# A decoder layer on one core: a second buffer for raw FFN weights, reordered sums, and five low parts of activation rows made by VectorE

## The edit

- A second raw buffer, at the place of down-weight buffers that are not yet in use. Gate strips from unit 2 on go there, up strips and the first gate strip stay in the old one. SP's loop loads gate strip f+1 when unit 2f's low parts are made and up strip f+1 when unit 2f+1's are. Two waits stand ahead of SP's loop, since the new buffer lies over the projection's data. The order of the down stage's raw buffers is turned and one wait added there.
- GpSimd's order in the projection stage: slot_mix(5), (7) and (8) each move ahead of a group of sums. H_sums starts its first two differences earlier.
- For odd p VectorE does save(p-1) ahead of residual(p), and low_right and high_right go between the halves of residual and norms. The save of the first P1 goes between the halves of the last norms, and `NEXT` for the second half moves up in `FIRST_ORDER`.
- The low parts of B11, B22, T1, T2 and T3 go from GpSimd to VectorE. B21, T4 and the difference between them stay on GpSimd, which waits for T3's low part first.

```diff
-        raw_gu = rw(2 * KD, P)
+        raw_gus = [rw(2 * KD, P), Region(stage_at + len(SPILLED) * HALF)(2 * KD, P)]
...
-        d_raw = [kp(v) for v in d_extra + d_near[2:4] + d_side]
+        d_raw = [kp(v) for v in [d_extra[2], d_extra[0], d_extra[1]] + d_near[2:4] + d_side]
...
-        dl_loaded, gu_loaded = weight_loaded[0:NR], weight_loaded[NR]
+        dl_loaded, gu_loaded = weight_loaded[0:NR], [weight_loaded[NR], w_pool_loaded]
...
-                       ("P1", 1), ("P2", 1), ("NEXT", 0), ("P6", 1), ("P7", 1), ("P5", 1), ("P3", 1), ("NEXT", 1), ("P4", 1)]
+                       ("P1", 1), ("P2", 1), ("NEXT", 0), ("NEXT", 1), ("P6", 1), ("P7", 1), ("P5", 1), ("P3", 1), ("P4", 1)]
...
-            def load_gu(f, w):
+            def load_gu(f, w, late=False):
+
+                x = 1 if w == 0 and late else 0
                 for h in range(2):
-                    sp.dma_start(raw_gu[:, h * KD:(h + 1) * KD, :], w_v[w][:, :, bass.ds(f * P + h * KF * P, P)]).then_inc(gu_loaded, 16)
+                    sp.dma_start(raw_gus[x][:, h * KD:(h + 1) * KD, :], w_v[w][:, :, bass.ds(f * P + h * KF * P, P)]).then_inc(gu_loaded[x], 16)
...
+            sp.wait_ge(mix_ready, TILES)
+            sp.wait_ge(x1_done, TILES)
...
             with sp.Fori(0, KF - 1) as f:
+                sp.wait_ge(w_low, f * 14 + 7)
+                load_gu(f + 1, 0, True)
                 sp.wait_ge(w_low, f * 14 + 14)
-                load_gu(f + 1, 0)
-                sp.wait_ge(w_low, f * 14 + 21)
                 load_gu(f + 1, 1)
                 spill_three(f)
                 spill(f, "T4", 8)
...
             for i, (s, kh, m) in enumerate(d_load):
+                if i == 1:
+                    sp.wait_ge(w_low, 14 * KF - 7)
...
-                pool.wait_ge(h2_ready, g * 4 + 2)
+                pool.wait_ge(h2_ready, g * 4 + 1)
+                pool.wait_ge(h2_read, 2 * g + 1)
                 nc.gpsimd.tensor_tensor(b11, b12, b11, ALU.subtract).then_inc(h2_sums, 1)
                 pool.wait_ge(h2_sums, g * 4 + 1)
                 nc.gpsimd.tensor_tensor(b12, b22, b12, ALU.subtract).then_inc(h2_sums, 1)
                 pool.wait_ge(h2_sums, g * 4 + 2)
+                pool.wait_ge(h2_ready, g * 4 + 2)
                 nc.gpsimd.tensor_tensor(b22, b22, b11, ALU.subtract).then_inc(h2_sums, 1)
...
             def t4(f):
+                pool.wait_ge(a_low, f * 8 + (A0 + 5))
+                pool.sem_inc(pool_due, 1)
                 low(f, "B21", saved["21"], 6)
...
-            w_sum(0)
+            w_sum(0, raw_qs[0])
+            slot_mix(5)
             h_sums(1)
-            slot_mix(5)
             slot_mix(6)
+            slot_mix(7)
             h_sums(2)
-            slot_mix(7)
-            w_sum(1)
             slot_mix(8)
+            w_sum(1, raw_qs[0])
             h_sums(3)
             h_sums(4)
             def up(f, last=False):
                 if not last:
-                    w_sum(2 * f + 2)
-                low(f, "B11", saved["11"], 1)
-                low(f, "B22", saved["22"], 2)
-                low(f, "T1", gated["12"], 3)
-                low(f, "T2", gated["22"], 4)
-                low(f, "T3", saved["11"], 5)
+                    w_sum(2 * f + 2, raw_qs[1])
                 if last:
                     t4(f)
                     low(f, "T4", saved["21"], 7)
             def gate(f):
                 t4(f - 1)
-                w_sum(2 * f + 1)
+                w_sum(2 * f + 1, raw_qs[0])
                 low(f - 1, "T4", saved["21"], 7)
...
-            def norms(p):
+            def norms(p, between=None):
                 s, n = p % 2, rows_of(tile_at(p))
                 act.wait_ge(o_done, p + 3)
                 rms(wide(s, n), s, n, xn[s][0:n, :], lambda i: stat[0:n, 4 * s + i:4 * s + i + 1], o_std, step, "eps_ws")
+                if between is not None:
+                    between()
                 act.wait_ge(x1_done, p + 1)
...
+                    raw_q = raw_qs[0 if w or isinstance(u, int) and u == 0 else 1]
                     if name == "A11":
-                        act.wait_ge(gu_loaded, u * 32 + 48)
+                        if isinstance(u, int) and u == 0:
+                            act.wait_ge(gu_loaded[0], 48)
+                        elif w:
+                            act.wait_ge(gu_loaded[0], u * 16 + 64)
+                        else:
+                            act.wait_ge(gu_loaded[1], u * 16 + 16)
...
-                norms(p)
+                if p == TILES - 1:
+                    norms(p, lambda: (act.wait_ge(p1_done, 1), save_1(0, 0, 0)))
+                elif p % 2 == 0:
+                    norms(p)
+                else:
+                    norms(p, lambda: high_right(p // 2))
                 if p % 2 == 0:
                     high_left(p // 2)
-                else:
-                    high_right(p // 2)
...
-            act.wait_ge(p1_done, 1)
-            save_1(0, 0, 0)
+            save_u(0, 0, "P6", 0)
             w_highs(1, 1, W_OPS[6:7])
-            save_u(0, 0, "P6", 0)
             save_u(0, 0, "P5", 0)
...
-            def residual(p):
+            def residual(p, between=None):
...
+                if between is not None:
+                    between()
                 dve.wait_ge(res_loaded[s], 16 * (p // 2 + 1) + RES0[s])
...
-                residual(p)
                 if p % 2 == 0:
+                    residual(p)
                     dve.wait_ge(h2_ready, p * 2)
-                save(p - 1)
+                    save(p - 1)
+                else:
+                    save(p - 1)
+                    residual(p, lambda: low_right(p // 2))
                 normed(p)
                 if p % 2 == 0:
                     low_left(p // 2)
-                else:
-                    low_right(p // 2)
...
+            def low(f, name, src, n):
+
+                dve.wait_ge(a_high, f * 7 + n)
...
+                nc.vector.tensor_tensor(row, src, high_row, ALU.subtract).then_inc(a_low, 1)
...
                 a_of(f, "22", c22_taken, f * 3 + 2, u * 2 + 2)
+                low(f, "B11", saved["11"], 1)
                 if not last:
...
                 nc.vector.tensor_tensor(gated["22"], saved["22"], gated["12"], ALU.subtract).then_inc(a_ready, 1)
+                low(f, "B22", saved["22"], 2)
+                low(f, "T1", gated["12"], 3)
                 dve.wait_ge(a_ready, f * 6 + 4)
-                dve.wait_ge(a_low, f * 8 + (A0 + 1))
                 nc.vector.tensor_tensor(saved["11"], gated["22"], saved["11"], ALU.subtract).then_inc(a_ready, 1)
                 if not last:
                     w_lows(u + 1, 0, W_OPS[5:7])
-                else:
+                low(f, "T2", gated["22"], 4)
+                low(f, "T3", saved["11"], 5)
+                if last:
```

30 lines of the change are left out of this document (18 added, 12 removed).

## The program it belongs to

```
x1 = x + rms_norm(mix @ w_out, g_post_mix)
h  = rms_norm(x1, g_pre_ffn)
a  = silu(h @ w_gate) * (h @ w_up)
y  = x1 + rms_norm(a @ w_down, g_post_ffn)
```

## Where the time went without the edit

| | us |
|---|---|
| median of 3 runs | 1531.13 (1528.35 to 1534.47) |
| the profiled execution | 1528.94 |
| its span | 1527.1 |
| TensorE busy | 1374.7 |
| VectorE busy | 914.0 |
| GpSimd busy | 679.0 |
| ScalarE busy | 669.3 |

### Profiler output for the unedited kernel

The page is one execution under the profiler, slowest core; times in us unless marked ns, Lnnn a source line. Parts: engine busy times, 40 slices in busy tenths (PEclk is TensorE's granted clock), DMA queues, the critical chain, the costliest instruction groups (busy, mean ns, idle before and its releaser), DMA issues.

```text
span 1527.1 us, 29368 instructions
## 1 busy us (share of the span) xinstructions
PE 1374.7 (90%) x11340; PEld 931.5 (61%) x11340; DVE 914.0 (60%) x1537; ACT 669.3 (44%) x1499; POOL 679.0 (44%) x609
## 2 busy tenths in 40 slices
PE   6499997887999879997978999999999999999996
PEld 4245543544444436564434777787777887888885
DVE  5687784685778736665556455556655655334343
ACT  5232324556667636664334344444444444321122
POOL 3233422686567620002353355455555553261423
PEclk9799997988999999998989999999999999999998
DMA  9556643000000076773321122222222225995733
GB/s 369 212 197 227 230 150 120 1 1 1 1 1 2 1 285 231 304 240 110 103 83 57 27 85 84 84 84 66 73 79 84 84 69 153 289 289 164 233 137 118
DMA packets 142712, 195.82 MB, mean 128 GB/s; under 512 B 5163, under 2 KB 121359, under 8 KB 139975
## 3 DMA queue, kind: packets, MB, share of 16 engines
q1 hardware_dynamic: 131039, 127.36, 27.0%
q0 software_dynamic: 11520, 67.11, 11.8%
q10 hardware_dynamic: 56, 0.01, 0.0%
HBM read 168.12 MB, written 30.75 MB: 130 GB/s over the span
## 4 chain that ended last, share of the span: by engine, by line
PE 28%; DVE 10%; DMA 9%; issue 7%; ACT 6%; POOL 2%; DVEq 1%; SPq 1%; ACTq 0%
PE psum L1963 17%; PE psum L1940 5%; DVE arena L2378 4%; DMA arena<-in_w_up 4%; DMA arena<-in_cache_kv_sel,sel_idx 3%; DMA arena<-in_w_gate 3%; DVE arena L2420 2%; ACT arena L2142 2%; PE psum L1220 1%; PE psum L1232 1%; PE psum L1258 1%; ACT arena L2177 1%; DVE arena L2426 1%; PE psum L1280 1%; ACT arena L2101 1%
## 5 line engine op out<-in xcount | busy, mean ns | idle before, releaser
L1963 PE MATMUL psum<-arena 128*128 128x272 f16 x5544 | 649.4, 279 | 26.4 <-ACT arena L2177 19.3
L1963 PEld LDWEIGHTS psum<-arena 128*128 128x128 f16 x5544 | 537.9, 97 | 136.6 <-ACT arena L2177 21.9
L2378 DVE SCALAR_TENSOR_TENSOR arena<-arena 128x512 f16<-128x512 f32 x154 | 144.7, 976 | 152.0 <-ACT arena L2142 152.0
L2867 PE MATMUL psum<-arena 128*128 128x512 f16 (+1 forms) x768 | 151.0, 354 | 0.0
L2631 POOL DMA_INDIRECT arena<-in_cache_kv_cmp,cmp_idx x64 | 80.8, 1263 | 133.6 <-PE psum L2893 98.2
L1854 POOL TENSOR_TENSOR arena<-arena 128x544 f16<-128x544 f32 (+1 forms) x77 | 105.4, 1379 | 73.9 <-ACT arena L2193 72.8
L1130 POOL TENSOR_TENSOR arena<-arena 128x768 f32<-128x768 f32 (+3 forms) x96 | 131.3, 1382 | 5.0
L999 ACT ACTIVATE arena<-psum,arena 128x384 f32<-128x384 f32 (+3 forms) x192 | 104.6, 552 | 56.2 <-DVE arena L1043 25.5
L2867 PEld LDWEIGHTS psum<-arena 128*128 128x128 f16 x768 | 74.0, 97 | 72.0 <-issue 3.3
L1940 PE MATMUL psum<-arena 128*128 128x512 f16 (+1 forms) x432 | 101.2, 396 | 16.8 <-POOL arena L1813 13.3
L2142 ACT ACTIVATE arena<-arena 128x512 f16<-128x512 f32 x154 | 89.8, 622 | 35.9 <-DMA arena<-in_w_up 28.3
(11 more groups left out here) (308 smaller groups left out, 1897.3 us busy)
## 6 DMA issues: line engine op xcount, KB each, us to landing
arena<-in_w_down SPq DMA_DIRECT2D x40, 704.0 KB, 8.5
ops_dram<-arena SPq DMA_DIRECT2D x44, 272.0 KB, 4.9
arena<-ops_dram SPq DMA_DIRECT2D x4, 2992.0 KB, 11.0
arena<-in_w_gate SPq DMA_DIRECT2D x22, 512.0 KB, 4.5
arena<-in_w_up SPq DMA_DIRECT2D x22, 512.0 KB, 4.7
arena<-in_x_prompt SPq DMA_DIRECT2D x16, 512.0 KB, 5.1
arena<-in_w_in SPq DMA_DIRECT2D x8, 908.0 KB, 10.3
arena<-in_cache_kv_win SPq DMA_DIRECT2D x8, 512.0 KB, 3.2
```

The costliest lines, as they stand in the source:

```text
L1963: ins = pe.matmul(out[:, 0:TC], w[wp][:, k, :], x[xp][:, k, c * TC:(c + 1) * TC], start=(first and k == 0 and i == 0), stop=(k == n_k - 1 ...
L2378: nc.vector.scalar_tensor_tensor(slots[w][name][1], raw_q[name], WS, slots[w][name][0], ALU.mult, ALU.subtract).then_inc(w_low, 1)
L2867: ins = pe.matmul(dst[:, 0:n], hT[s][xp][:, k, :], w_in[wp][:, k, c0:c0 + n], start=(k == 0 and i == 0), stop=(k == KD - 1 and i == 2))
```

## Forecast, written ahead of the run

TensorE's waits after 740 us, in projection, first products and loop, were taken as the bound. Gains of 23.4 + 13.7 - 0.5 = 36.6 us from 1528.94 give 1492.3, forecast 1493 with 2.2 us from profiled run to median; range 1483 to 1508.

## On the chip

Faster: a run takes 2.4% less time than it did.

The changed kernel takes 1496.07 us (median of four runs, 1494.37 to 1496.80) against 1532.80 us before (four runs beside them): a ratio of 0.976, 95% interval 0.973 to 0.979. Its profiled execution took 1496.32 us, 32.6 less than that of before. The forecast was 36.6 less.

A forecast was written before the change was run, and what follows sets the result against it.

The forecast's parts named there:

- signs of being wrong: Moved lows at 1.6 us, ScalarE waiting for in_w_gate, TensorE waiting at P5, or an FFN that begins after 820.
- Front: Output projection and first FFN products: slot_mix waits and slow clock go, 17.1 + 6.3 = 23.4 us gained; ends 18 and 26.
- First products: First unit's 16 FFN products and one turn: 24.4 us in the new order against 30.8, of which 6.3 us counted.
- Loop: Loop of units, 862 to 1265 us: 13.7 us gained of 18.7 us of waits, 0.5 left per iteration; ends 7 and 18.7.
- Cover of 1.3 us at P5: Loop: P6 is saved by 967.3 and P5 wants it at 968.6, so no new wait, with 1.3 us of cover.
- Last unit: In front of the down operands of slots 1 and 2 VectorE runs about 1.2 us later; 0.5 us charged once.
- SP's queue fits by 0.6 us: W_gate's load, behind the spill of T4, reaches ScalarE at 985.9; A11 is due at about 986.5.
- Rival 1: Gate half: both meetings lost in each iteration, P3 1.1 us late; loop gain 7.7 us, time 1499; chance 0.22.
- Rival 2: VectorE becomes the bound: each moved low costs 1.60, P5 waits 3.1 us, loop -12 us, 1517; chance 0.08.
- Rival 3: Late w_gate load slides GpSimd's w_sum beside the five lows; P5 waits 6.8 us, 26 us slower, 1557; chance 0.03.
- Rival 4: Front gains only half of its 23.4 us as sums become the bound at every second tile; 1505; chance 0.08.
- The rule: VectorE with both inputs in SBUF contends with GpSimd reading SBUF; the loser is blocked, so gate-half meetings cost full price.

The follow-up runs named there:

- experiments 2 and 9: Both edit the changed kernel. 2: one raw buffer, all seven low parts on GpSimd, 1515.64 us. 9: S1 to S4 parts of unit 0 one tile earlier, 1494.75 us.
- experiment 3: The changed kernel with its five moved low parts back on GpSimd, second raw buffer and new front kept: 1498.93 us, ratio 0.9788 to the kernel before.
- experiment 6: The changed kernel with five unused 128x544 subtractions on GpSimd in each up half, beside VectorE's moved low parts: 1558.93 us, ratio 1.0169 to the kernel before.
- experiment 5: The changed kernel with one more unused 128x544 subtraction on VectorE in each up half, behind T3's low part: 1505.16 us, ratio 0.9826 to the kernel before.

## Afterwards

### Why the prediction was right, point by point

The time lay 3 us above the forecast of 1493, inside the range, and on the side forecast. Yet one of the prediction's own signs of being wrong came true: the FFN began after 820 us (820.60). The terms:

- **Front, 23.4 us; measured 14.3,** below its lower end of 18. This is the term that was mis-sized. The projects were as the sum had them: no wait for slot_mix, project(6) at its end at 788.2 us (788.4 in the forecast). The step that failed is the one behind it, "I take 10.5 and get 798.9" for w_sum(1), and the 5.4 us for h_sums(3). W_sum(1) began at 804.17, 16.0 us behind that end, and h_sums(3) took 6.95 us; these are 5.3 and 1.5 us, and the small rest goes the other way, for the FFN is 6.6 us late (820.6 against 814.0). I had kept every row of VectorE at its length of before while moving the GpSimd rows that stood beside it. I priced such meetings with care in the loop and not at all in the front, where a GpSimd row is a tile of 1024 columns and costs more.
- **First products, 24.4 us; measured 27.0.** All of the 2.6 us is the low clock behind the start's wait: 60 products took 9.76 us, and 7.12 in experiments 2 and 9. Experiment 2 had the longer wait, so this part of the miss is chance. The order as such gave what the walk through it said. The sum had let a wait of 1.8 us stay and charged it no clock, though the earlier trace rows show that price.
- **Loop, 13.7 us; measured 18.9.** The wait went almost whole (1.3 us left of 18.7), and the one iteration at the low clock went with it, which the sum had not counted. The meetings cost their 1.9 us as the upper bound said; the earlier start absorbed them. From the take of P4 to P3 it is 8.98 us, 9.3 in the forecast. I had charged 0.5 us in each iteration for a late start that never came.
- **The moved low parts at 0.73 us** (0.72 measured), S2, the T3 sum, S3 and S4 at 0.68 to 0.72 instead of 1.60, S4 waiting 0.7 for ScalarE (0.64): right. "P4's take stays within 1 us of where it is": right by experiment 3, 9.48 against 9.55 us.
- **Cover of 1.3 us at P5**: 1.1 by experiment 6. But what decided was P3, which had 0.1 (experiment 5).
- **Last unit, 0.5 us**: 0.36 in one wait, 0.6 in all.
- **SP's queue fits by 0.6 us**: it fitted by less. The rows show the issue of w_gate behind the spill, and ScalarE's wait at its first use:

```profile
1001.66 0.54 SPq L1753 DMA_DIRECT2D ops_dram<-arena  x1
...
1002.74 1.14 SPq L1732 DMA_DIRECT2D arena<-in_w_gate  x2
...
1008.79 1.15 ACT L2158 ACTIVATE arena<-arena 128x512 f16<-128x512 f32 x2 [0.17 <-DMA arena<-in_w_gate]
```

Two errors of opposite sign, -9.1 and +5.2 us, left the sum 4.0 us off. That the total was near is luck in part; the loop's mechanism was right, and the front's size was not.

**The rivals.** Rival 1 (both meetings lost in each iteration) named a cost that did come, ten times of ten, yet not its wait: the start was not late. Rival 2 (the low parts at 1.60 us) fell, for the reason given against it: GpSimd has nothing to do there. Experiment 6 made that reason false, and it would have been worse than priced: not 1517 (1520 with the 2.2 us between profiled time and median that the forecast adds, and this sum left out) but 1559 us, for the rows between the low parts meet as well and the clock falls behind each wait. Rival 3 (slower, by GpSimd's work sliding into that stretch) is the same mechanism, and experiment 6 puts it at 1559, near its 1557; its trigger, a late load of w_gate, did not come. Rival 4 (half of the front) is what happened to the front: 14.3 us against its 11.7, and the loop's surplus hid it.

**The rule.** The Trainium skill, page SBUF — State Buffer, section Who interferes with whom, has the loser of a meeting blocked for the whole of the other's instruction. Experiment 6 agrees more closely than the earlier trace rows could: VectorE's 128x544 row rises from 0.72 to 1.86 us, by 1.14, and GpSimd's row of that shape takes 1.15 while VectorE idles (969.29 in the earlier trace rows). The rule was weighed for the gate half alone. It should have been put to each place where the new order set a GpSimd row beside a VectorE one.

### What to carry over

When a change reorders one of two engines that hold each other up, the rows of the other don't keep their length: list what stands beside each of them in the new order, and price each new meeting with the whole row of the other engine. A wait removed upstream of such a pair gives back little, for the pair's own chain ends at the same time; ask what ends last once the wait is gone, then once more. And look for the consumer with the least cover, not the first one: here P5 had 1.1 us and P3, later in the same unit, had 0.1. Last, test each part of a change alone: of the two in this loop the second buffer did nearly all, and the five moved low parts added nothing that could be measured.
